# Down bias taken out of the expert loop, index search put among the projections, query rows transposed later

**Profile.** The page is one execution under the profiler, slowest core; times in us unless marked ns, Lnnn a source line. Parts: engine busy times, 40 slices in busy tenths (PEclk is TensorE's granted clock), DMA queues, the critical chain, the costliest instruction groups (busy, mean ns, idle before and its releaser), DMA issues. The chain is left out here.

```text
span 1883.9 us, 23619 instructions
## 1 busy us (share of the span) xinstructions
PE 1748.8 (93%) x8082; PEld 1358.6 (72%) x8082; DVE 1417.1 (75%) x1457; ACT 1128.1 (60%) x1141; POOL 217.7 (12%) x229
## 2 busy tenths in 40 slices
PE   5989966788999879999999999999999999999996
PEld 4665733446888757888787788878778877877884
DVE  3234388663325478999999999999999999999993
ACT  4342444664223246777777777777777777777772
POOL 0000000000000030121121111112111211211110
PEclk9996956899999779999999999999999999999998
DMA  6310400002224458999999999999999999999990
GB/s 219 115 47 1 134 1 23 1 1 90 89 90 166 178 192 315 355 369 350 347 364 363 349 354 364 365 348 363 362 350 355 363 368 344 358 364 347 355 358 11
DMA packets 106435, 465.74 MB, mean 247 GB/s; under 512 B 17468, under 2 KB 19708, under 8 KB 73549
## 3 DMA queue, kind: packets, MB, share of 16 engines
q1 hardware_dynamic: 93504, 442.28, 62.2%
q0 software_dynamic: 10768, 22.22, 4.5%
q10 hardware_dynamic: 2108, 0.53, 0.1%
HBM read 459.56 MB, written 21.01 MB: 255 GB/s over the span
## 5 line engine op out<-in xcount | busy, mean ns | idle before, releaser
L1756 DVE TENSOR_TENSOR lo<-raw,hi 128x2048 fp32r<-128x2048 f32 x384 | 869.1, 2295 | 82.4 <-ACT hi L1600 82.4
L1600 ACT ACTIVATE hi<-raw 128x2048 fp32r<-128x2048 f32 x384 | 734.5, 1919 | 162.7 <-PE bank L1408 160.8
L1406 PE MATMUL bank<-hi,xT_hi 128*128 128x512 f32 x1024 | 409.9, 400 | 6.9 <-DVE xT_lo L1761 4.4
L1408 PE MATMUL bank<-hi,xT_lo 128*128 128x512 f32 x1024 | 400.8, 391 | 0.0
L1407 PE MATMUL bank<-lo,xT_hi 128*128 128x512 f32 x1024 | 400.6, 391 | 0.0
L1406 PEld LDWEIGHTS bank<-hi,xT_hi 128*128 128x128 f32 x1024 | 193.4, 189 | 55.6 <-issue 10.5
L1408 PEld LDWEIGHTS bank<-hi,xT_lo 128*128 128x128 f32 x1024 | 193.4, 189 | 41.5
L1407 PEld LDWEIGHTS bank<-lo,xT_hi 128*128 128x128 f32 x1024 | 193.7, 189 | 37.3
L1406 PE MATMUL bank<-hi,aT_hi 128*128 128x512 f32 x512 | 204.2, 399 | 2.6 <-DVE aT_lo L1761 2.6
L1407 PE MATMUL bank<-lo,aT_hi 128*128 128x512 f32 x512 | 200.8, 392 | 0.0
L1408 PE MATMUL bank<-hi,aT_lo 128*128 128x512 f32 x512 | 200.6, 392 | 0.0
(11 more groups left out here) (274 smaller groups left out, 2157.9 us busy)
## 6 DMA issues: line engine op xcount, KB each, us to landing
raw<-w_gate_up SPq DMA_DIRECT2D x256, 1024.0 KB, 7.2
raw<-w_down SPq DMA_DIRECT2D x128, 1024.0 KB, 7.0
w_raw<-w_in SPq DMA_DIRECT2D x16, 1024.0 KB, 5.1
hankel<-vec_dram POOLq DMA_DIRECT2D x4, 1024.0 KB, 6.5
w_raw<-w_out SPq DMA_DIRECT2D x4, 1024.0 KB, 5.0
x_in<-x SPq DMA_DIRECT2D x4, 512.0 KB, 6.8
x<-x SPq DMA_DIRECT2D x1, 2048.0 KB, 7.7
w_raw<-w_branch_a SPq DMA_DIRECT2D x2, 1024.0 KB, 5.8
```

The source lines that it names most:

```text
L1406: te.matmul(out, a[0], b[0], start=first, stop=False)
L1408: return te.matmul(out, a[1], b[0], start=False, stop=last)
L1600: ac.activation(hi[k][:], raw[slot(s, p, m, RAW)][:], ACT.Copy).then_inc(unit_hi, 1)
L1756: ve.tensor_tensor(lo[k][:], raw[slot(s, p, m, RAW)][:], hi[k][:].bitcast(F32), ALU.subtract).then_inc(unit_lo, 1)
```

**Old kernel.**

| what | value |
|---|---|
| median of 3 runs | 1885.22 us (1883.14 to 1890.26) |
| profiled execution, its own time | 1885.59 us |
| its span | 1883.9 us |
| mean granted clock | 0.943 |
| TensorE matmul busy | 1748.8 us, 93% |
| VectorE busy | 1417.1 us, 75% |
| ScalarE busy | 1128.1 us, 60% |
| first index product starts | 139.62 us |
| first matmul of the fifth group of projections | 169.88 us |
| first row gathered for an expert is asked for | 670.87 us |
| first gate-and-up matmul | 681.62 us |
| last matmul of a down bias starts | 1867.3 us |

**Task.**

```python
# DSA indexer: which 128 keys each query may look at
act = relu(einsum('bthd,bsd->bths', iqb, ik) * idx_scale)
score = einsum('bths,bth->bts', act, iwb)
score = where(causal, score, NEG)
sel = top_k(score, n_keep)          # n_keep = 128
...
# experts, blocks of 128 rows
def run_block(args):
    tok, g, e = args
    xb = x_pad[tok]
    hu = xb @ w_gate_up[e] + b_gate_up[e]
    y = clamped_swiglu(hu) @ w_down[e] + b_down[e]
    return y * g[:, None]
...
out = zeros.at[row_tok].add(ys)     # then the residual x is added
```

**Patch.** There are three parts.

1. Index search: the 24 index products are issued in pairs inside the third group of projections (DSA queries), 8 pairs in its first half and 4 in its second. Their relu goes through four buffers in place of two. The rounds of top 8 are spread over places on VectorE between the weight splits: 36 of 48 now run before attention. ScalarE no longer does a part of the scaling of the probabilities in attention (`ACT_SCALED`); VectorE does all of it.
2. The DSA query rows are transposed after the fifth group of projections in place of before the index products.
3. Down bias: for each block of 128 tokens, one pair of matmuls makes the sum of gate times down bias over the experts chosen (`gate_cols` by `down_parts`), ScalarE copies it to `ybuf`, and GpSimd adds it to `out` in HBM, four times in all, at the first expert. The two bias matmuls at the end of each down step are gone.

```diff
-    EARLY_ROUNDS = 5
+    INDEX_AT = ((1, 3), (1,))
+    ROUNDS_AT = dict(bq_normed=10, unit8=7, aq_normed=4, unit10=7, unit11=2, windows=0, k_normed=6)
+    EARLY_ROUNDS = sum(ROUNDS_AT.values())
-    idx_act = [sb(f"idx_act{i}", [P, S], 2 * i) for i in range(2)]
+    idx_act = [sb(f"idx_act{i}", [P, S], 156 + 2 * i) for i in range(4)]
...
+        def index_pair(i):
+
+            if i == 0:
+                te.wait_ge(proj_out, 8)
+                te.wait_ge(ik_copied, 16)
+            else:
+                te.wait_ge(idx_relu, 2 * i)
+            for n in (2 * i, 2 * i + 1):
+                qi, h = n // NH + 1, n % NH
+                half = slice((h % 2) * HD, (h % 2) * HD + HD)
+                te.matmul(bank[:, 4 + n % 2, 0:(qi + 1) * P], iqT[half, h // 2, qi * P:(qi + 1) * P],
+                          ikT[half, 0:(qi + 1) * P], start=True, stop=True).then_inc(idx_made, 1)
...
+                    if g == G_BQ and kk in INDEX_AT[half]:
+                        index_pair(2 * t + kk // 2 if half == 0 else 8 + t)
...
         project_group(G_AQ)
+
+        project_group(G_CS)
         te.wait_ge(normed, NT + 2)
         transpose_q("bqT", bq_rows)
-
-        te.wait_ge(proj_out, 8)
-        te.wait_ge(ik_copied, 16)
-        for n in range(N_RELU):
...
-        project_group(G_CS)
         te.wait_ge(normed, NT + 3)
         transpose_q("aqT", aq_rows)
...
-            if n - 1 in ACT_SCALED:
-                v, c = logit[(n - 1) % 5][:, 0:keys(items[n - 1])], items[n - 1]["col"]
-                ac.wait_ge(coef_made, scaled_by(ACT_SCALED, n - 1))
-                ac.activation(v, v, ACT.Copy, scale=coef[:, c:c + 1]).then_inc(p_scaled_act, 1)
...
+        split_unit(4)
+        split_unit(5)
+        ve.wait_ge(vec_stored, 16)
+        for n in range(16):
+            add_index(n)
+        split_unit(6)
+        for n in range(16, N_RELU):
+            add_index(n)
+        split_unit(7)
+        ve.wait_ge(gains_scaled, 2)
+        norm_rows(2, bq_rows[:], bq_gain[:].unsqueeze(1).to_broadcast([P, NT * NH, HD]))
+        rounds("bq_normed")
+        split_unit(8)
+        rounds("unit8")
+        split_unit(9)
+        norm_rows(3, aq_rows[:], aq_gain[:].unsqueeze(1).to_broadcast([P, NT * NH, HD]))
+        rounds("aq_normed")
         split_unit(10)
+        rounds("unit10")
         split_unit(11)
+        rounds("unit11")
...
+        rounds("k_normed")
         norm_rows(5, kc_rows[:], k_gain[0:N_CMP, 0:2, :], sq=junk[0:N_CMP, 0:P].rearrange("p (a b) -> p a b", a=2), parts=N_CMP)
```

The experts:

```diff
+        for t in range(NT):
+            pl.wait_ge(base_out, t + 1)
+            if t >= 1:
+                pl.wait_ge(base_stored[(t - 1) % 2], 16 * ((t + 1) // 2))
+            pl.indirect_dma_start(out_rows, bass.IndirectOffsetOnAxis(row_index[:, t:t + 1], 0), ybuf[t % 2][:], None,
+                                  bounds_check=S - 1, oob_is_err=False, compute_op=ALU.add).then_inc(base_stored[t % 2], 16)
+        pl.wait_ge(base_stored[1], 32)
         store(0, 0)
...
+        te.wait_ge(gate_rows_made, 1)
+        for t in range(NT):
+            m = transpose(bank[:, 7, t * P:(t + 1) * P], gate_rows[:, t].rearrange("p a c e -> p (a c e)"))
+        m.then_inc(gate_cols_made, 1)
...
-            for n in range(2):
-                i = te.matmul(bank[:, 4 + n, :], pick[p][:], b_parts[:, 2 * D + n * 512:2 * D + n * 512 + 512],
-                              start=False, stop=True)
-            i.then_inc(y_made, 1)
...
+        def base_rows(t):
+
+            if t == 0:
+                te.wait_ge(down_parts_made, 1)
+                te.wait_ge(busiest_made, 1)
+            else:
+                te.wait_ge(base_out, t)
+            for n in range(2):
+                i = te.matmul(bank[:, 4 + n, :], gate_cols[:, t * P:(t + 1) * P], down_parts[:, n * 512:n * 512 + 512],
+                              start=True, stop=True)
+            i.then_inc(base_made, 1)
+
+        gate_up_step(0, 0, 2, act_turn=lambda: x_transpose(16, 1, 2), base=base_rows)
+        te.wait_ge(base_out, NT)
...
+        def base_copy(t):
+            ac.wait_ge(base_made, t + 1)
+            if t >= 2:
+                ac.wait_ge(base_stored[t % 2], 16)
+            ac.activation(ybuf[t % 2][:], yb, ACT.Copy).then_inc(base_out, 1)
+
         for m in range(AHEAD):
+            base_copy(m)
             split(1, 1, m)
+        for t in range(AHEAD, NT):
+            base_copy(t)
         sigmoid(0)
...
+        ve.wait_ge(entries_made, 3)
+        for c in range(2):
+            part = ve.reduce_sum(gate_rows[:, :, 0, c, :],
+                                 entries[:, :, 1 + c, :].bitcast(F32).rearrange("p (t k) e -> p t e k", t=NT), axis=AX.X)
+        step(part)
+        ve.tensor_copy(gate_rows[:, :, 1], gate_rows[:, :, 0]).then_inc(gate_rows_made, 1)
```

More of the change, by code:

```diff
@@ L214, in pre_moe @@
     AUX = ["vec0", "vec1", "ik", "ckvT", "kv"] + [f"bias{h}" for h in range(2 * NH)] \
-        + [f"bqT{c}" for c in range(4)] + ["ck", "cv"] + [f"aqT{c}" for c in range(4)] \
+        + ["ck", "cv"] + [f"bqT{c}" for c in range(4)] + [f"aqT{c}" for c in range(4)] \
         + ["hid", "kT0", "kT1", "kcvc", "kT2", "kT3", "kT4", "kcT"]
@@ L240, in pre_moe @@
     N_ITEMS = len(items)
-    ACT_SCALED_END = 52
     NSA_ITEMS = sum(it["kind"] != "dsa" for it in items)
-    ACT_SCALED = [n for n in range(ACT_SCALED_END) if items[n]["kind"] in ("sel", "win") and items[n]["h"] % 2 == 1]
-    def scaled_by(engine_items, n):
-        return sum(i <= n for i in engine_items)
     def keys(it):
@@ L535, in add_mask, with scores_whole @@
             te.matmul(s_bank(n)[:, 0:keys(it)], ident_r[:], mask[it["qi"]][:], start=False, stop=True).then_inc(s_made, 1)
+        def scores_whole(n):
+            scores_part(n, 0, keys(items[n]))
+            if items[n]["kind"] == "dsa" and items[n]["qi"] > 0:
+                te.wait_ge(sel_masked, items[n]["qi"])
+                add_mask(n)
         def score_pair(a, b):
@@ L541, in score_pair @@
                 bank_free(n)
-            if any(items[n]["kind"] == "cmp" for n in pair):
+            if any(items[n]["kind"] == "cmp" for n in pair) or len({(items[n]["kind"] == "dsa", keys(items[n])) for n in pair}) > 1:
                 for n in pair:
@@ L546, in score_pair @@
                     else:
-                        scores_part(n, 0, keys(items[n]))
+                        scores_whole(n)
                 return
@@ L562, in transposes @@
             it = items[n]
[L563 to L566, removed]
+            te.wait_ge(p_scaled, n + 1)
             if n >= 2:
@@ L708, in square_rows, with relu @@
                           rows, ACT.Square).then_inc(squared, 1)
+        def relu(n):
+            w = (n // NH + 2) * P
+            ac.wait_ge(idx_made, n + 1)
+            if n >= 4:
+                ac.wait_ge(idx_added, n - 3)
+            ac.activation(idx_act[n % 4][:, 0:w], bank[:, 4 + n % 2, 0:w], ACT.Relu, scale=HD ** -0.5).then_inc(idx_relu, 1)
         for g in range(NG):
+            if g == G_BQ:
+                for n in range(16):
+                    relu(n)
             if g + 1 < NG:
@@ L713, in scalar @@
             for t in range(NT):
+                if g == G_BQ:
+                    relu(16 + 2 * t)
+                    relu(17 + 2 * t)
                 wait_bank(g, t)
@@ L755, in scalar @@
                 square_rows(aq_rows[:])
-                for c in range(4):
-                    aux_copy(f"bqT{c}", bqT[:, c, :], aux(f"bqT{c}"))
                 root(3, NT * NH)
[L759 to L765, removed]
             elif g == G_CS:
@@ L770, in scalar @@
                 for c in range(4):
+                    aux_copy(f"bqT{c}", bqT[:, c, :], aux(f"bqT{c}"))
+                for c in range(4):
                     aux_copy(f"aqT{c}", aqT[:, c, :], aux(f"aqT{c}"))
@@ L773, in scalar @@
         ac.wait_ge(proj_out, 24)
+        ac.wait_ge(idx_added, N_RELU)
         ac.activation(k_square[:], k_rows[:].rearrange("p t j d -> p (t j) d"), ACT.Square).then_inc(squared, 1)
@@ L939, in vector, with add_index @@
         norm_rows(1, ckv_rows[:], ckv_gain[:].unsqueeze(1).to_broadcast([P, NT, P]))
[L940 to L949, removed]
+        def add_index(n):
             qi, h = n // NH + 1, n % NH
@@ L953, in vector, with rounds @@
             if h == 0:
-                if qi == 1:
-                    ve.wait_ge(aux_made, AUX.index("bias15") + 1)
-                ve.tensor_scalar(score[qi][:], idx_act[n % 2][:, 0:w], iw[:, qi, h:h + 1], None, ALU.mult).then_inc(idx_added, 1)
+                ve.tensor_scalar(score[qi][:], idx_act[n % 4][:, 0:w], iw[:, qi, h:h + 1], None, ALU.mult).then_inc(idx_added, 1)
             else:
                 ve.wait_ge(idx_added, n)
-                ve.scalar_tensor_tensor(score[qi][:], idx_act[n % 2][:, 0:w], iw[:, qi, h:h + 1], score[qi][:],
+                ve.scalar_tensor_tensor(score[qi][:], idx_act[n % 4][:, 0:w], iw[:, qi, h:h + 1], score[qi][:],
```

(80 more changed lines are left out.)

2 lines of the change are left out of this document (removed).

**Forecast.** The prediction took TensorE to bound the experts, the half-clock index search to hold up the projections and VectorE to bound attention; 1885 - 13 - 19 - 18 + 2 + 7 = 1844 us, range 1824 to 1866.

**After the run.**

| | before | changed |
|---|---|---|
| median | 1886.11 us (1883.14 to 1890.26, 4 runs) | 1825.52 us (1822.67 to 1826.81, 4 runs) |
| profiled execution, its own time | 1885.59 us | 1826.47 us |
| its span | 1883.9 us | 1824.5 us |
| mean granted clock | 0.943 | 0.957 |
| TensorE matmul busy | 1748.8 us | 1705.1 us |

A forecast was written before the change was run, and what follows sets the result against it.

The forecast's parts named there:

- The index search: Among the projections: put between projection matmuls, the search should cost about 14 us instead of 30, a gain of 16.
- The fifth group: In the projections: the compressed-key projection no longer starts at half clock, 3 us more gained.
- The rounds among the projections: On VectorE: the top-8 rounds land in its idle time among the projections, only 2 us lost there.
- Attention: 31 rounds leave, about 32 us of VectorE; scaling returning from ScalarE takes some 4; 18 us counted as gained.
- The step that other engines take over as limits: In attention: TensorE and ScalarE take over as limits in part, so only 18 us are counted as gained.
- The expert loop: TensorE never rests, 0.221 us per matmul; dropping two down-bias matmuls for each of 32 experts saves 14 us, counted as 13.
- The base rows: Before and in the first expert: reductions, transposes, matmuls and copies to ybuf waiting for two stores cost about 7 us.
- The DMA share: In the expert loop: the share is already 0.95, so 13 us are counted instead of 14.
- The way to slower: 36 rounds (about 36 us) stall the projections, base-row stores hold the first expert 15 us: near 1900 us; slower 0.03.

**Why the time fell within the range and two terms did not hold.**

The kernel took 1825.52 us where 1844 was forecast, near the lower end of the range of 1824 to 1866. The main cause of the 60.6 us is work taken off the engine that set the pace, in three stages. With the rounds of top 8 (a MAX8 and a MATCH_REPLACE8 on VectorE each) put back into attention the changed kernel took 1841.98 us, 16.5 more. With the index search and the transposes of the DSA query rows back behind the fourth group of projections too it took 1868.57, another 26.6. With only the down bias put back into the expert loop and the base rows taken out, it took 1839.13 us, 13.6 more than as changed. If these add up, 3.4 us are left over (1885.59 - 1868.57 - 13.6). They fit the 3.5 us by which the NSA part of attention differs, 160.9 us before and 157.4 with rounds and search back. Two things differ there, the scaling of the probabilities and the rule by which two items' scores are computed in parts or whole, and no run separates them.

**The index search** was to cost about 14 us inside the third group of projections in place of 30. Right: the third group became 11.6 us longer, and the 30.3 us of search on its own were gone. The fifth group was to gain 3 us of clock. From its first matmul to its last copy it went from 24.3 to 22.8 us, so 1.5. Before, its first matmuls started 0.43 us apart and not 0.227. What was not in the sum: the transposes of the DSA query rows had 6.1 us of TensorE's time to themselves, with waits for copies, and the later part became only 3.0 longer where they went. So the projections gave 23.5 us, where 19 less 2 was forecast.

**The rounds among the projections** were to cost 2 us. No cost can be seen: attention starts at 210.0 us of the span with 36 rounds ahead of it and with 5. But four traces with the same code up to there have this start at 208.6 to 212.6 us, so 2 us could hide in it. The idle time was there, and little more: from 124 to 177 us of the span VectorE was busy 50.44 of 53 us with the rounds and 19.48 without them, while TensorE was busy 50.54 and 50.08.

**Attention** was to give 18 us for 32 us of VectorE's work, by a judgement and not a sum. The two traces show 19.5, of which the rounds are 15.9 by the traces and 16.5 by the medians. The rest is the 3.6 us between the kernel before and the one with the rounds back, and there was no term for that. So the number is in part luck. The 31 rounds took 34.2 us of VectorE and not 32, and the scaling that came back 4.4, as counted (VectorE's work in this stage was 125.3 us before and 129.7 with the same rounds and all the scaling). The step that other engines take over as limits was right for TensorE. From 240 to 300 us VectorE waited 15.9 us for TensorE's scores, and with the rounds back 0.3. In 240 to 270 us VectorE was busy 18.62 us and TensorE 25.29 at a granted clock of 0.73, between its two levels. For ScalarE it is not shown: it was busy 16.39 of those 30 us.

**The expert loop** is a step that failed: "so 0.221 us each", and from it 64 x 0.221 = 14 us. Dividing busy time by the number of matmuls gives the mean of all and not the price of these. The bias matmuls have 64 rows among matmuls of 128. Starts were up to 0.34 us apart around them in place of 0.227, so a pair cost 0.87 us. A step fell from 36.08 to 35.15 us, over 31 steps 29 us, twice what was forecast. The proof is a run of the kernel before in which the bias matmuls only got 64 more rows, all zero: it took 1857.36 us, 28.2 us less, with the same number of matmuls. The Trainium skill, page "TensorE: Matmul & The Clock Gate", section "Why this matters for your kernels", says of a matmul with few rows: "K=32 single mm = same time as K=128". For the duration this trace agrees, 0.393 us in the middle for the 64 rows of the gate-and-up bias and 0.389 for 128 rows. The starts tell more: each change between the two row counts costs 0.2 us, and a group of four matmuls of 64 rows 0.43 us extra, hardly more than a pair with 0.41.

**The base rows** were to cost about 7 us, part of it in the routing chain. That was too little and in part at the wrong place. The first expert became 13.0 us longer, and without the base rows the kernel took 1813.43 us, 12.1 less. Four stores through two buffers wait for each other: the third copy waited 7.83 us for the first store to land, the fourth 5.71 us for the second. The second store was itself asked for only when the first had landed, 11 us after its row was ready, so the fourth copy's wait comes from the order of the stores as well as from the two buffers. No run took the two apart. TensorE stood idle 7.9 us more than without the base rows, and was busy 4.8 us more, part of it at the lower clock after the wait. The routing chain lost nothing: from the sum over chosen experts to the first `row_hot` it lasted 9.3 us before and after, since VectorE's two new reductions, 1.02 us each, lie where it had been waiting for TensorE's `place`.

**The DMA share** was counted as 1 us of brake. There is no sign of one: it rose from 0.95 to 0.96 and the traffic from 357 to 364 GB/s, while ScalarE went on waiting for TensorE.

The two misses in the experts, 29 for 13 and 13 for 7, went against each other; the stage gave 16.6 us for a forecast 6. That is 10.6 of the 18.5 us by which the time came out below 1844; the projections are 6.5 and attention 1.5. The way to slower, rounds that hold up the weight splits and stores that hold the first expert for 15 us, came true in its second half alone: 13.0 us. Its time of 1900 us was not worked out from its terms; 36 us for 2 and 15 for 7 give 1886.

**What to carry to other kernels.**

- A small matmul on a saturated TensorE is priced by the starts of its neighbours, not by its duration or by the mean. Where its row count differs from those around it, pad it with zero rows first: in the kernel before this alone was worth 28.2 us, for two groups in each step. The changed kernel still has one such group in each step; by 32 x 0.43 us, an estimate that no run tried, another 14 us lie there.
- A chain that bounces between TensorE, ScalarE and VectorE is best issued in pieces between dense matmuls: it cost 11.6 us instead of 30.3, since the dense ones fill its waits, at a granted clock of 1.00 in place of 0.50.
- When work moves off the loop into one place ahead of it, count the buffers there and look at what each store waits for. Four stores, through two buffers and each behind the one before it, took back 12 us of the 29 that the loop had given.

**What the runs showed of the hardware.**

- A change between matmuls of 128 and of 64 rows, 512 columns wide, costs TensorE about 0.2 us each time at full clock. It shows as two steps of start to start of 0.32 to 0.34 us in place of 0.227, the one across the change and the next one. Between two matmuls of 64 rows the starts are 0.233 to 0.235 us apart. A group of 64 rows costs 0.41 us (two matmuls) or 0.43 us (four) beyond 0.227 each, and nothing beyond it over 128 rows.
- TensorE counted as busy 24.95 of 30 us in the search on its own and was granted a clock of 0.50 all the same, with 47 matmul records in that time. In the third group of projections, where the same products stand among dense matmuls, it was busy 34.00 of 34 us at 1.00. A matmul record of the index products took 0.923 us in the middle in the one place and 0.535 in the other.
- The four stores that add a block of 128x1024 to `out` took 5.9 to 12.3 us from issue to landing, beside the stream of expert weights.
- The same attention code lasted 141.4, 140.6 and 135.4 us in its NSA part in three kernels that differ only in the experts, at granted clocks of 0.72, 0.72 and 0.77. In attention 6 us between two traces therefore say nothing by themselves, and the medians have to confirm them.
